# A hybrid block on 8 cores: two weight pieces interleaved tile by tile at the front, and both spectrum sums on VectorE

### What does this kernel compute?

```python
mx = silu(c) @ w_mod + b_mod                     # shift and scale of both norms, two gates
hx = rmsnorm(x, g_norm1) * (1 + sc1) + sh1       # the modulated tokens
px = hx @ w_in                                   # A | Q K V | hyena (x0, x1, v) | conformer | gates
x0, x1, v = split(dwconv3(px[hyena]))            # a convolution of 3 taps on each channel
u = x1 * v
filt = sin-MLP(features of the lag) @ w4 * window
y = irfft(rfft(u, 2048) * rfft(filter, 2048))    # long convolution, both directions
hyena = (x0 * (y + u * skip)) @ w_h_out
merged = sum of 4 branches * sigmoid(gates)      # attention, short conv and conformer are the others
x = x + g1 * (merged @ w_o); x = x + g2 * swiglu(modulated rmsnorm(x))
```

### What does the change do?

Two parts, made together. **The front.** The load order becomes `mod` 0 to 3, `u` 0, `mod` 4 to 7, and `MOD_COLS` pairs the first half of the scale with the first half of the shift, so that channel tiles 0 to 3 can be finished with four chunks. TensorE goes tile by tile through pieces 0 and 1 together (`piece_tile`), with the rows and columns of the second half between the tiles; these two pieces and piece 2 have banks and, for piece 2, a place in SBUF (`third_hi`, `third_lo`) of their own. VectorE's order is written out tile by tile; one third of the range reduction of the third argument stands before tile 3, the rest behind the eighth tile. VectorE folds the eight tiles of squares into one with three additions (`s_sqs`), so `token_sums` is one product instead of eight, and it moves from behind piece 1 to the middle of piece 3. The first `lag_block` moves from behind piece 2 to behind piece 3, `own_chunk(0)` from behind piece 4 into the middle of piece 5, `late` 0 to 2 from s = 3, 4, 6 to s = 5, 6, 7. GpSimd splits pieces 4 and 5 before it shifts the context tokens. Behind `u` 1 the loads are `own` 0, `u` 2, `u` 3, `late` 0, `own` 1, `late` 1, `own` 2 instead of `late` 0, `u` 2, `own` 0, `u` 3, `late` 1, `own` 1, `own` 2. ScalarE issues its three small loads (`dl`, `skip_row`, `w4_sb`) behind `row_out(2)`. **The sums.** `combine(j)` adds `pb` to `accb` on VectorE; GpSimd's loop and `s_pim` go. `qraw` and `qsq` move in SBUF, and the load of `own` 8 no longer waits for the query's transpose; that of `gate` 6 waits for `s_hy`.

```diff
-CHUNKS = [("mod", j) for j in range(6)] + [("u", 0), ("mod", 6), ("mod", 7)]
-CHUNKS += [("u", 1), ("late", 0), ("u", 2), ("own", 0), ("u", 3), ("late", 1), ("own", 1), ("own", 2)]
+CHUNKS = [("mod", j) for j in range(4)] + [("u", 0)] + [("mod", j) for j in range(4, 8)]
+CHUNKS += [("u", 1), ("own", 0), ("u", 2), ("u", 3), ("late", 0), ("own", 1), ("late", 1), ("own", 2)]
-MOD_COLS = (D, D + HALF, 0, HALF)
+MOD_COLS = (D, 0, D + HALF, HALF)
...
-                elif CHUNKS[n] == ("own", 8):
-
-                    sp.wait_ge(s_qtr, 1)
...
-            for j in range(1, NBLK):
-                pool.wait_ge(s_prod, j + 1)
-                nc.gpsimd.tensor_tensor(accb[:, :, :], accb[:, :, :], pb[:, j % 2, :, :], ALU.add).then_inc(s_pim, 1)
-                pool.wait_ge(s_pim, j)
...
-                pe.wait_ge(s_sq2, 1)
-                for k in range(KT):
-                    mm = mmul(bank(7)[:, 0:NT - T], ones, sq2[:, k, :], start=k == 0, stop=k == KT - 1)
-                mm.then_inc(s_sum, 1)
+                pe.wait_ge(s_sqs, 1)
+                mmul(bank(7)[:, 0:NT - T], ones, sq2[:, 0, :], start=True, stop=True).then_inc(s_sum, 1)
...
+            pe.wait_ge(s_ftk, 1)
+            for k in range(KT):
+                pe.wait_ge(s_hlo, k + 1)
+                for s in range(2):
+                    if k == 0:
+                        pe.wait_ge(s_split, s + 1)
+                    if k == 2 and s == 1:
+                        mod_columns(3)
+                    mm = piece_tile(s, k)
+                    if k == KT - 1:
+                        mm.then_inc(s_up, 1)
+                if k == 0:
+                    mod_rows(4)
+                    mod_rows(5)
+                if k == 1:
+                    mod_columns(2)
+                    mod_rows(6)
+                    mod_rows(7)
+
+            for s in range(2, 2 * NB):
                 pe.wait_ge(s_split, s + 1)
-                if s >= 2:
-                    pe.wait_ge(s_cv, s - 1)
+                if s > 2:
+                    pe.wait_ge(s_cv, (1, 2, 4, 5, 6)[s - 3])
                 for k in range(KT):
+                    if k == 4 and s == 3:
+                        token_sums()
+                    if k == 4 and s >= 4:
                         lag_block(2 * s - 7)
+                    if k == 4 and s == 5:
+                        pe.wait_ge(s_ho, 1)
+                        own_chunk(0)
+                    mm = piece_tile(s, k)
...
+            scale_columns(0)
+            scaled(0)
+            take_argument(2)
+            shift_columns(0)
+            piece_lo(0)
+            tokens_lo(0)
+            scaled(1)
+            piece_lo(1)
+            scaled(2)
+            tokens_lo(1)
+            scaled(3)
+            tokens_lo(2)
+            own.done(ts(f_k[:, :], f_a[:, :], float(1 / (2 * np.pi)), magic, ALU.mult, ALU.add))
+            own.done(ts(f_k[:, :], f_k[:, :], magic, None, ALU.subtract))
+            own.done(stt(out=f_a[:, :], in0=f_k[:, :], scalar=-p1, in1=f_a[:, :], op0=ALU.mult, op1=ALU.add))
+            tokens_lo(3)
+            scale_columns(1)
+            scaled(4)
+            scaled(5)
+            shift_columns(1)
+            tokens_lo(4)
+            tokens_lo(5)
+            scaled(6)
+            tokens_lo(6)
+            scaled(7)
+            tokens_lo(7)
+            reduce_argument(2)
...
-                if j >= 3:
-                    dve.wait_ge(s_pim, j - 2)
...
                 if j:
+                    dve.wait_ge(s_prod, j + 1)
+                    tt(accb[:, :, :], accb[:, :, :], pb[:, j % 2, :, :], ALU.add)
                     own.done(tt(acca[:, :, :], acca[:, :, :], pa[:, :, :], ALU.add))
```

More of the change, by code:

```diff
@@ L334, in layer_program @@
         s_sq2 = sem("s_sq2")
+        s_sqs = sem("s_sqs")
         s_ss = sem("s_ss")
@@ L487, in chunk_load @@
                     sp.wait_ge(s_used, 7)
-                elif CHUNKS[n] == ("late", 0):
+                elif CHUNKS[n] == ("own", 0):
                     sp.wait_ge(s_used, 8)
@@ L627, in _ @@
             for b in range(2):
-                mm = mmul(bank(4 + b), ones, sqs[:, b * HALF:(b + 1) * HALF], start=True, stop=True)
+                mm = mmul(bank(SQUARE_BANK + b), ones, sqs[:, b * HALF:(b + 1) * HALF], start=True, stop=True)
             mm.then_inc(s_sum, 1)
@@ L695, in own_chunk, with piece_tile @@
                 mm.then_inc(s_used, 1)
-            for s in range(2 * NB):
+            def piece_tile(s, k):
+                hi, lo = piece_place(s)
+                for half in range(2):
+                    t = slice(half * HALF, (half + 1) * HALF)
+                    c = slice(k * P, (k + 1) * P)
+                    mm = mm3(bank(PIECE_BANK[s] + half), hi[:, c], lo[:, c],
+                             h_hi[:, k, t], h_lo[:, k, t], k == 0, k == KT - 1)
+                return mm
+            pe.wait_ge(s_ftk, 1)
@@ L698, in _ @@
+            for s in range(2, 2 * NB):
                 pe.wait_ge(s_split, s + 1)
-                if s >= 2:
-                    pe.wait_ge(s_cv, s - 1)
+                if s > 2:
+                    pe.wait_ge(s_cv, (1, 2, 4, 5, 6)[s - 3])
                 for k in range(KT):
[L702 to L710, removed]
-                        lag_block(2 * s - 7)
[L712 to L716, removed]
+                    if k == 4 and s == 3:
+                        token_sums()
+                    if k == 4 and s >= 4:
+                        lag_block(2 * s - 7)
+                    if k == 4 and s == 5:
+                        pe.wait_ge(s_ho, 1)
+                        own_chunk(0)
+                    mm = piece_tile(s, k)
@@ L717, in _ @@
                 mm.then_inc(s_up, 1)
-                if s == 2:
+                if s == 3:
+                    pe.wait_ge(s_cv, 3)
                     pe.wait_ge(s_const, 48)
                     pe.wait_ge(s_fh, 1)
[L721 to L730, removed]
+                if s >= 3:
+                    lag_block(2 * s - 6)
@@ L1094, in _ @@
             row_out(1)
-            row_out(2)
             piece_hi(0)
             act.wait_ge(s_mod, 2)
[L1098 to L1103, removed]
-                func(h_hi[:, k, 0:T], xr[:, k, 0:T], ACT.Identity, bias=mod[:, k, 0:1]).then_inc(s_hh, 1)
+            tokens_hi(0)
+            piece_hi(1)
+            tokens_hi(1)
+            tokens_hi(2)
+            row_out(2)
+            for o, i in ((dl[:, :], deltas), (skip_row[:, :], skip), (w4_sb[:, :], w4)):
+                act.dma_start(o, i).then_inc(s_const, 16)
+            tokens_hi(3)
+            row_out(3)
+            act.wait_ge(s_mod, 4)
+            for k in range(4, KT):
+                tokens_hi(k)
             act.wait_ge(s_xc, 16)
@@ L1319, in take_argument @@
                                 vcol("freq"), ALU.add, ALU.mult))
+                if n == 2:
+                    own.wait()
+                    signal(s_ftk)
+                    return
                 own.wait()
@@ L1326, in reduce_argument @@
                 a, k = f_a[:, 0:width], f_k[:, 0:width]
-                for part in (p1, p2, p3):
+                for part in (p1, p2, p3) if n < 2 else (p2, p3):
                     own.done(stt(out=a, in0=k, scalar=-part, in1=a, op0=ALU.mult, op1=ALU.add))
@@ L1376, in piece_lo, with tokens_lo @@
                 tt(wlo[:, s, :], part, whi[:, s, :].bitcast(F32), ALU.subtract).then_inc(s_split, 1)
[L1378 to L1393 removed]
+            def tokens_lo(k):
+                dve.wait_ge(s_xn, k + 1)
+                dve.wait_ge(s_hh, k + 1)
+                stt(out=h_lo[:, k, 0:T], in0=xr[:, k, 0:T], scalar=mod[:, k, 0:1],
+                    in1=h_hi[:, k, 0:T].bitcast(F32), op0=ALU.add, op1=ALU.subtract).then_inc(s_hlo, 1)
+            scale_columns(0)
[25 more added lines that the diff above has]
+            reduce_argument(2)
             def token_scale():
@@ L1540, in _ @@
                     own_out(s - 4)
-                if s in (3, 4, 6):
-                    late((3, 4, 6).index(s), macc)
+                if s >= 5:
+                    late(s - 5, macc)
             dve.wait_ge(s_ownev, NB)
```

120 lines of the change are left out of this document (59 added, 61 removed).

### What does the profiler show before the change?

One profiled execution on the slowest core, in us unless ns is written; L12 is line 12 of the kernel. 1 busy time (PEld: TensorE's weight loads), 2 busy tenths in 40 slices (PEclk: granted clock), 3 DMA queues, 4 the chain that ended last, 5 costly groups with the idle time before them and its releaser, 6 DMA issues.

```text
span 600.1 us, 6397 instructions; the slowest of 8 cores (590.4 to 600.1 us)
## 1 busy us (share of the span) xinstructions
PE 548.2 (91%) x2452; PEld 395.3 (66%) x2452; DVE 430.6 (72%) x637; ACT 225.3 (38%) x249; POOL 81.4 (14%) x62
## 2 busy tenths in 40 slices
PE   1467999999999999998998999999999869999996
PEld 0124778786787788886766655455558657888885
DVE  4888985785453799988363679783638879787884
ACT  2524520142332003003211123345766575666561
POOL 0000325204022053420003432000000000000000
PEclk9986989998899899999998999989898968888899
DMA  8994820032610603128887997976879997999800
GB/s 232 331 342 171 258 71 0 1 105 106 210 31 40 211 0 141 72 85 271 278 276 209 341 329 257 328 280 209 283 248 312 347 359 260 320 335 330 297 0 35
DMA packets 21120, 124.74 MB, mean 208 GB/s; under 512 B 2145, under 2 KB 4321, under 8 KB 7266
## 3 DMA queue, kind: packets, MB, share of 16 engines
q1 hardware_dynamic: 19072, 119.05, 59.6%
q10 hardware_dynamic: 2018, 5.29, 3.0%
HBM read 123.80 MB, written 0.52 MB: 207 GB/s over the span
## 4 chain that ended last, share of the span: by engine, by line
PE 83%; DMA 6%; DVE 5%; ACT 2%; SPq 2%; issue 1%; DVEq 0%; ACTq 0%
PE ps L681 17%; PE ps L683 16%; PE ps L682 16%; PE ps L773 11%; PE ps L693 8%; DMA mod_w<-in_w 5%; PE ps L579 2%; PE ps L601 2%; DVE raw_lo L1655 2%; PE ps L656 1%; PE ps L666 1%; PE ps L665 1%; PE ps L875 1%; PE ps L894 1%; DMA raw<-in_w 1%
## 5 line engine op out<-in xcount | busy, mean ns | idle before, releaser
L1655 DVE TENSOR_TENSOR raw_lo<-raw,raw_hi 128x2048 fp32r<-128x2048 f32 x45 | 101.6, 2288 | 19.4 <-ACT raw_hi L1046 19.2
L1046 ACT ACTIVATE raw_hi<-raw 128x2048 fp32r<-128x2048 f32 x45 | 84.9, 1909 | 20.7 <-PE ps L683 11.9
L773 PE MATMUL ps<-raw,ho 128*128 128x512 f32 x144 | 67.9, 626 | 0.0
L681 PE MATMUL ps<-h_hi,whi 128*128 128x512 f32 x128 | 55.5, 434 | 4.6 <-DVE h_lo L1388 4.6
L693 PEld LDWEIGHTS ps<-ho,raw 128*128 128x128 f32 x384 | 48.5, 196 | 8.4 <-issue 4.9
L683 PE MATMUL ps<-h_hi,wlo 128*128 128x512 f32 x128 | 52.2, 408 | 0.0
L682 PE MATMUL ps<-h_lo,whi 128*128 128x512 f32 x128 | 52.1, 407 | 0.0
L693 PE MATMUL ps<-ho,raw 128*128 128x130 f32 (+1 forms) x384 | 50.0, 290 | 1.9 <-DMA raw<-in_w 1.9
L773 PEld LDWEIGHTS ps<-raw,ho 128*128 128x128 f32 x144 | 27.9, 199 | 33.5 <-issue 33.5
L681 PE MATMUL ps<-whi,h_hi 128*128 128x512 f32 x112 | 45.2, 404 | 0.0
L683 PE MATMUL ps<-whi,h_lo 128*128 128x512 f32 x112 | 44.4, 397 | 0.0
(11 more groups left out here) (250 smaller groups left out, 976.7 us busy)
## 6 DMA issues: line engine op xcount, KB each, us to landing
raw<-in_w SPq DMA_DIRECT2D x99, 1024.0 KB, 8.5
mod_w<-in_w SPq DMA_DIRECT2D x8, 1024.0 KB, 28.2
xr<-in_xc SPq DMA_DIRECT2D x8, 512.0 KB, 13.0
a_b<-in_bias ACTq DMA_DIRECT2D x8, 320.0 KB, 7.5
xr<-in_xc SPq DMA_DIRECT2D x1, 1024.0 KB, 12.4
modr<-in_gbias ACTq DMA_DIRECT2D x1, 1024.0 KB, 13.3
ho<-in_xc SPq DMA_DIRECT2D x1, 632.0 KB, 14.3
xo_t<-in_xown ACTq DMA_DIRECT2D x1, 512.0 KB, 10.9
```

Of the source, the lines that this page charges most:

```text
L681: mmul(o, a_hi, b_hi, start=start, stop=False)
L773: mm = mmul(o, x[:, k0 + k, :], place[:, k * width:(k + 1) * width], start=start and k == 0, stop=stop and k == n - 1)
L1046: return nc.scalar.activation(o, i, f, **kw)
L1655: tt(raw_lo[SLOT[WHERE[kind, i]]][:, :], place[:, :], hi_place(kind, i)[:, :].bitcast(F32), ALU.subtract).then_inc(s_lod, 1)
```

### How long did it take before?

| | us |
|---|---|
| median of 3 runs of the kernel before | 605.61 |
| lowest and highest of the three | 605.06, 612.92 |
| the profiled execution, its own time | 601.92 |
| span of its slowest core (core 5), first to last instruction | 600.1 |
| spans of its 8 cores | 590.4 to 600.1 |
| TensorE, VectorE, ScalarE, GpSimd busy in that span | 548.2, 430.6, 225.3, 81.4 |
| mean granted TensorE clock, core 5 | 0.924 |

### What happened to the run time?

Change in run time: -1.6%.

The changed kernel took 596.83 us (median of 4 runs, 596.25 to 597.25). The kernel before, run beside it, took 605.06, 605.61, 612.92 and 619.43 us. The ratio is 0.984, 95% interval 0.981 to 0.988: 1.6% less, under the 2% that I had taken as what a measurement tells from no change.

A forecast was written before the change was run, and what follows sets the result against it. TensorE, busy 91% of the span, was taken as the bound. Core 5: 7.4 + 5.3 - 1.8 - 3.0 - 2.5 + 3.4 - 1.5 = 7.3, span 592.8, median 598.3 us; range 592.0 to 603.5, chance 54%.

The forecast's parts named there:

- The front: Pieces 0 and 1: first product at 42 instead of 50.55, end at 73.2, 7.4 us earlier (bounds 3 and 8.7).
- stay at 1.2 GHz: Rival, interleaved stage: TensorE keeps the low clock, pieces 0 and 1 end near 99; about 624 us, 3%.
- the order of loads doesn't do what it says: Rival, front: `u` 0 lands at 45.5, first tile starts at 48, 4.6 us are gone; 602.9 us, 15%.
- The collision of piece 2 with a tile: Front: GpSimd splits piece 2 beside tiles 6 and 7, costing VectorE 2.3 us and TensorE 1.3.
- By that rule alone: Front: VectorE would stand for all 3.36 us of GpSimd's subtraction, and the front would give 6.3 us.
- Token sums: Seven of eight products go, gaining 5.3 us; TensorE's waits for late VectorE charged 1.8 (bounds 0 and 3.5).
- VectorE becomes the bound: Rival, pieces 2 to 5: splits of pieces 3, 4 and 5 cost 10.2 us instead of 1.8; 606.7 us, 10%.
- Load of `own` 1: At `own_chunk(1)`: TensorE waits for the load queued behind `late` 0, 3.0 us lost (bounds 0 and 3.3).
- `scores(0)`: Last `gate_row` ends 2.45 us later behind the added sums; `scores(0)` waits, 2.5 us lost (bounds 1.2 and 2.5).
- clock after new waits: TensorE's clock after three possible new waits: one charge taken, 1.5 us lost (bounds 0 and 4.5).
- `own` 8: Load issued 16 us earlier: TensorE's wait and slow products go, 3.4 us gained on core 5, nothing on core 4.
- What I moved whole: Keys and values, attention and feed-forward shift unchanged; a changed length of such a stage would make the forecast wrong.

The follow-up runs named there:

- second set: Later runs on one chip: changed kernel unaltered as base 578.6 us, kernel before 581.4 us, beside further variants of the changed kernel.
- three sets: Follow-up runs, each set on its own chip with both kernels; unaltered changed kernel against the kernel before: ratios 0.988, 0.994 and 0.993.
- sums_only: Kernel before with only the second sum of the products moved to VectorE: 586.2 us against 581.9 (ratio 1.008).
- first set: Follow-up runs on one chip: changed kernel unaltered as base 589.6 us, kernel before 595.7 us, beside variants of the changed kernel.

### Why was the prediction right, and where not?

I had forecast 598.3 us (span 592.8) and it took 596.83 (span 594.7). The span was 1.9 us longer than forecast and the time 1.5 shorter. That the time came so near is luck in part: I carried over 5.5 us between span and median (605.61 - 600.1) from the kernel before, and for the changed kernel they are 2.1 apart. The main mechanisms are those I named, in the places I named; one on VectorE's path was left out, several terms were mis-sized, and some of them cancel. None of the rivals came as a whole. Core 4, for which I had forecast a gain of 3.9, gained 6.1.

**The front**, 7.4: measured 6.9 (80.60 to 73.66). `u` 0 was there when ScalarE rounded it at 38.17, the first product came at 42.41 (42). TensorE did not stay at 1.2 GHz: its granted clock from 42 to 60 us was 0.89, and 0.66 before. My sum had a slip, 16 tiles of 1.40 are 22.4 and not 22.0. The late loading of `u` 0 priced the order at 4.7, near the 4.6 of the rival "the order of loads doesn't do what it says", which did not come. The collision of piece 2 with a tile cost VectorE 1.9 (3.18 - 1.28), where I took 2.3, but TensorE only 0.33. In the three pairs of rows above VectorE stands until GpSimd's subtraction is through. By the Trainium skill (SBUF — State Buffer, section Who interferes with whom) a VectorE instruction with two SBUF inputs contends with a GpSimd instruction that reads SBUF; the three pairs agree. By that rule alone I had given 6.3, as if TensorE paid all of it, and it did not. I had also read one row wrongly: the 2.83 us of the earlier trace rows are a step with one SBUF input, and not of the kind with two. It stood all the same, till 0.6 us after GpSimd's end (74.04 and 73.42).

**Token sums**, 5.3 less 1.8: the products were priced right (5.73 against 0.5), VectorE's lateness was not. It made waits of 0.91 and 1.67 in this execution, 2.6 us, and 1.85 and 1.68, 3.5 us, on core 4 of the second set, the upper bound that I had put aside. For the first wait my path was right nearly to the row: "splits of pieces 3 and 4 hold up the two-input steps by some 2 us: 91.8", and the sum was ready at 91.82, with `f_h` 2.1 us longer (3.44 for 1.36). What that sentence has too much is piece 3, whose split lengthened no step there. The step that failed is the second wait. I had named the path (`token_scale`, the first `tap`), but put it under one charge of 1.8 with the first, without the split of piece 5. That split met `rstd` (1.46 for 0.59) and `xr` (4.37 for 2.29) there, some 3 us that I had in the rival "VectorE becomes the bound" but not in the sum. Holding GpSimd back recovered 5.1 us. So that rival was real in kind, but passed on were 2.6 to 3.5 us and not 10.2.

**Load of `own` 1**, 3.0: measured a wait of 0.66 on core 5. The chunk was in use 9.1 us after SyncE had issued it (129.58 to 138.66), where I had taken the slowest landing of the pair, 10.9 us, for the rule. In other runs the wait was 0 on some cores and up to 2.97 on one (core 0 of the second set). The 32 products took 1.0 more than before (5.45 for 4.47) at a granted clock of 0.81 from 136 to 150 us. Cores 0, 2, 4 and 7 did not wait and took 5.30 to 5.36, so this is not a charge of the wait; I count it here only since it stands in this place.

**`scores(0)`**, 2.5, and clock after new waits, 1.5: measured 5.4 together. The idle time grew by 2.7, near the 2.5 of the sum, but the clock charged 2.7 and not 1.5, since it was low for the scores and into the gates. I had allowed one such charge, of the size of 32 short products; what stood behind this wait was 24 matmuls of 512 columns. The second sum alone on the kernel before costs 4.3 us, its removal gives 4.0.

**`own` 8**, 3.4 on core 5: the wait of 1.85 went and the products took 3.74 and not 5.41, 3.5 together. On the whole kernel the release could not be told from nothing.

**What I moved whole** did not stay whole: the keys and values took 85.5 us and not 83.5 in this profiled execution, which I had named as the sign by which the forecast would be wrong. The granted clock from 190 to 272 us, before and then after (start and end, length, busy, clock, DMA share, GB/s), is lower, with no new wait in the stage; over the stage itself it is 0.97 and 0.93 as well. Why is not shown:

```profile
190.00:272.00 82.00, 82.00 (x366) 0.97 0.31 100
```

```profile
190.00:272.00 82.00, 80.75 (x346) 0.93 0.33 116
```

Ahead of it the sign was the other: from the end of piece 1 to the keys and values the changed kernel gained 3.1 us, where my steps, measured, give 5.6 - 2.6 - 1.6 = 1.4.

By these terms: 6.9 + 5.6 - 2.6 - 1.6 - 5.4 + 3.5 = 6.4. The three stretches beside them, +1.7, -2.0 and the last one's -0.9, make 5.2, and the spans stand 5.4 apart. My 7.3 stands 0.9 from the 6.4, since the charge for `own` 1 was 1.4 too high and those for VectorE and `scores(0)` together 2.2 too low.

Why the gain differs, 9 us for the result and 6, 3 and 3 in the three sets, is shown only in part. The kernel before ran in the sets at mean granted clocks of 0.944, 0.976 and 0.977, and its profiled cores before at 0.924 to 0.937, so the gain was smaller where the clock was higher. `sums_only` has the old front at the high clock. From the end of piece 1 to the keys and values the old order took 114.8 us for the result (mean of eight cores) and takes 110.7 there. The changed one took 112.8 for the result and 110.7 in the second set: 109.5 to 109.8 on cores that do not wait for `own` 1, and 113.0 on the one that waits 2.97 us. Its first part, up to `own_chunk(0)`, takes 51.2 to 51.5 us at either clock, with its waits for VectorE longer at the higher one. So at the high clock the old order became faster by 4.1 us and the new one by 2.1, and between these two places nothing was gained any more. No experiment here sets the clock, and nothing more is shown.

### What carries over to other kernels?

When work moves to another engine, look at the last round, not at the total: VectorE took over seven additions of 1.2 us, and only those of the last two rounds mattered, because the row that TensorE waited for stood behind them. Put what another engine waits for ahead of sums that are read later. And when one engine stands while another reads, as VectorE here, give the one that is off the path a wait, so that it works where nobody is held up.

### What did the runs show of the hardware?

A VectorE operation with two operands in SBUF stood completely while GpSimd subtracted: `f_h` 3.44 against 1.36 us, `xr` 4.37 against 2.29, each ending within 0.2 us of one clean duration after GpSimd's end, while GpSimd's own subtraction, begun first, took 2.39 to 2.61. With two added waits on GpSimd both were back at 1.36 and 2.29. A step with one SBUF operand stood as well (2.83 for 0.76), while the convolution steps that read PSUM kept their 1.28 us beside a subtraction (the split of piece 3, 75.27 to 77.66 us). A wait of 3.5 us on TensorE cost up to 3.0 more behind it through the clock (3.36 for 1.77 and 8.51 for 7.13, core 4 of `sums_only`), but not always: on core 0 of the base of the first set both took their 1.77 and 7.13, and a wait of 0.95 cost nothing. And the same program, the kernel before, took 605 us for the result and 595.7, 581.4 and 581.9 in the three sets: 24 us apart, more than any change here moved it. The sets were on three chips; on which the result was taken is not known, and nothing here separates the chip from the hour.
